# Rotary halves by DMA instead of by TensorE, and the index queries ahead of the first keys

## The chip, the cores and the metric

The kernel runs on the 8 cores of one Trainium2 chip. Each core has TensorE (PE; its weight loads are shown apart as PEld), VectorE (DVE), ScalarE (ACT), GpSimd (POOL) and SyncE (SP), which issues most DMAs; each engine works through its own list of instructions in order and is kept in step with the others by semaphores. The metric is the device time in microseconds of the slowest core.

## The reference

One inference step of a hybrid encoder trunk with a prompt of 1024 rows and 32 new sample rows behind a cache of 1024. One projection `x @ w_in` gives eight heads of forgetting attention (fq, fk, fv and a forget gate), eight query heads and two key heads of sparse attention (dq, dk, dv), and an indexer of four query heads and one key (iq, ik, and weights iw). The sparse queries and keys and the index queries and keys get a partial rotary embedding: of each head of 64 dimensions the first 16 are turned in two halves of 8,

```
x1, x2 = x[..., :8], x[..., 8:16]
[x1 * cos - x2 * sin, x2 * cos + x1 * sin, x[..., 16:]]
```

The indexer's score of a query and a key is the sum over its heads of iw times relu(iq . ik); the 256 best admissible keys of each query are attended by the sparse heads. Both attention groups feed one output projection, a layer norm, a gated FFN and a second layer norm. Keys, values, gates and index keys are outputs too.

## The kernel before

Each core computes all keys and values (1056 rows, laid out as 128 dimensions on the partitions by 1056 columns) and the queries, attention and FFN of its own 128 prompt rows and 4 sample rows. Everything is written out by hand: each engine's list is one Python function, and its order is the order of the text.

The projection goes by units of 128 output columns, numbered by `UNITS`: ik and dk in step with the arriving x (the first stage), then fk0, iq0, iq1, fk1 and so on, the query units fq and dq last. A unit of keys or values is 8 k-steps of 9 products (`keys`, L993 to L995: x and the weight are both split into a high and a low part, three products for each of three column thirds). A query unit is 8 plain products over the core's own 132 columns (`queries`, L1012). Weights come through a ring of three places, issued by SP in the order of the units (`load`); ACT makes the high part (`split_high`), POOL the low part (`split_low`; DVE does it for the first three units), and ACT copies the sums out of PSUM (`keys_out`, `queries_out`, counted by `unit_out`).

A rotary result is `x * cos + turned(x) * sin`, where `turned` puts each half in the other's place, with a minus on one. TensorE makes it by a product with a constant matrix:

- ik: `turn_ik`, three thirds between the k-steps of fk0, with two products each (L1023 copies ik to both halves of the partitions, L1024 turns it); DVE combines them with the tables (L1454 to L1457).
- iq: one product over both units (L1095); DVE combines (L1463 to L1471) and raises `iq_ready`.
- dk: `turn_dk` (L1053), three thirds behind the index logits; ACT copies them out (L688), POOL combines (L888 to L891).
- dq: `rotate_queries` (L1265), between the transposes `turn(2)` and `turn(3)` of the attention; ACT copies out (L763), POOL combines (L925 to L934) and raises `dq_ready`.

The index logits (`index_logits`, six steps, L1039 to L1045) are woven with the k-steps of fk1. ACT takes each through a relu, DVE sums them into a score and then searches the 256th largest value of each row in 32 rounds.

The attention goes over 18 items, fox heads first, then the sparse heads, with the sample's items between. `qk` makes logits, DVE's `softmax_max` adds the mask and takes the maximum, ACT's `exp`, TensorE's `turn` (transposes), copies by ACT and DVE, `weigh`. ACT's list around the change reads: exp(5), turned_out(4), `split_dq`, `split_dk`, exp(6), turned_out(5), sums_out(0). `split_dq` (L775) waits for `dq_ready`, `split_dk` (L770) casts dk; POOL then makes the low parts of both, which the first logits of the sparse heads, `qk(9)` (L1145), wait for. TensorE's list there reads: turn(5), qk(7), turn(6) (which waits for exp(6)), weigh(1), qk(9).

SP's list behind the query units: the loads of dq1 to dq3 (which wait for the places of fq0 to fq2), const_second, the four caches of the sample (past_fk, past_fv, past_dk, past_dv), the store of the sample's mask to DRAM (L552), a wait until it has landed, five DMAs that spread it over heads (L558), and then `load_2`, the weights of the output projection and the FFN.

Of the kernel before, what the change touches and what calls it, by code (L numbers as in the profile page):

```python
# [12 lines left out]
F32 = mybir.dt.float32  # L13
# [3 lines left out]
ALU = mybir.AluOpType  # L17
# [3 lines left out]
P = 128  # L21
# [36 lines left out]
UNITS = ["ik", "dk", "fk0", "iq0", "iq1", "fk1", "fk2", "fk3", "fv0", "fv1", "fv2", "fv3", "dv",  # L58
# [12 lines left out]
PIECES = [slice(0, 2), slice(2, KD)]  # L71
X_STEPS = KD + 2
# [19 lines left out]
USERS = {4: [("unit", "dq0"), ("rotary", 0), ("logits", FOX_S), ("turn", FOX_S), ("logits", DSA_S), ("group", 4), ("group", 5), ("pick", FOX_S), ("pick", DSA_S), ("group", 8)],  # L92
         7: [("unit", "dq3"), ("rotary", 0), ("group", 0), ("group", 1), ("group", 2), ("group", 3), ("group", 6), ("group", 7)]}
# [29 lines left out]
def build(nc, d):  # L123
    from contextlib import ExitStack
    with ExitStack() as ctx:
# [10 lines left out]
        eps = at("eps", [P, 1], F32)  # L136
        early_root = at("early_root", [P, 1], F32)
# [54 lines left out]
        dk_turn = Places(nc, mask_at, mask_at + 4 * ROWS)("dk_turn", [P, ROWS], F32)  # L192
# [108 lines left out]
        dk_turned, v_turned, dq_turned, iw_done = sem("dk_turned"), sem("v_turned"), sem("dq_turned"), sem("iw_done")  # L301
        iw_flipped, iw_rows_out, ik_copied = sem("iw_flipped"), sem("iw_rows_out"), sem("ik_copied")
# [5 lines left out]
        gate_act, log_done, relu_done, dk_out = sem("gate_act"), sem("log_done"), sem("relu_done"), sem("dk_out")  # L308
        v_out, dq_out, exp_done, eT_first, inv_out = sem("v_out"), sem("dq_out"), sem("exp_done"), sem("eT_first"), sem("inv_out")
# [68 lines left out]

        def thirds(ap):
            return ap.rearrange("p (c n) -> p c n", c=3)  # L380
# [34 lines left out]
        def wait_bank(eng, bank, me):  # L415
# [7 lines left out]
            elif kind == "rotary":  # L423
                eng.wait_ge(dq_out, 2)
# [12 lines left out]
        def _(sp):  # L437
# [40 lines left out]
            sp.dma_start(xo[:, :, :], d["x_own"]).then_inc(own_loaded, 16)  # L478
            load(3)
            load(4)  # L480
            sp.dma_start(w_iw[:, :, :], d["w_iw"]).then_inc(small_loaded, 16)
            sp.dma_start(b_forget[HD:HD + HEADS, :], d["b_forget"]).then_inc(small_loaded, 16)
            load(5)
# [3 lines left out]
            sp.dma_start(mask[:, 0:SEQ], d["admissible"]).then_inc(adm_loaded, 16)  # L487
            load(6)
            sp.wait_ge(ik_turned, 3)
            sp.dma_start(ikff[0:HEADS, 0:PAST], d["past_logfT"]).then_inc(gates_loaded, 16)  # L490
            sp.wait_ge(ik_out, 3)
# [14 lines left out]
            sp.dma_start(d["dkT"], dkT[:, :]).then_inc(stored, 16)  # L506
            sp.dma_start(mask[:, 0:SEQ], d["causal"]).then_inc(causal_loaded, 16)
# [47 lines left out]
            for cut in range(CUTS):  # L555
                for cols, keys in ((slice(0, CUT), slice(cut * CUT, (cut + 1) * CUT)), (slice(CUT, CUT + NEW), slice(PAST, KEYS_S)))[:1 + (cut == 0)]:
                    of_row = d["mask_s"][:, keys].unsqueeze(0).broadcast_to((HEADS, OS, cols.stop - cols.start))
                    sp.dma_start(mask_s[cut * SAMPLE_ROWS:(cut + 1) * SAMPLE_ROWS, cols], of_row).then_inc(mask_s_loaded, 16)  # L558

# [12 lines left out]
        def _(act):  # L572
# [93 lines left out]
            nc.scalar.copy(iw_spread[:, :], pp[:, 7, 272:272 + IDX_H]).then_inc(iw_spread_out, 1)  # L666

            act.wait_ge(x_lo_done, X_STEPS)
            for n in range(INDEX_STEPS):
# [3 lines left out]
                elif n == 1:  # L673
# [3 lines left out]
                    split_high(4)  # L677
# [21 lines left out]
            nc.scalar.activation(gate[gates, :], gate[gates, :], ACT.Ln, bias=1.0).then_inc(log_done, 1)  # L699
            split_high(6)  # L700
            act.wait_ge(gate_step, 1)
            nc.scalar.activation(gate[gates, :], ikff[gates, :], ACT.Copy, scale=-1.0).then_inc(logf_done, 1)
            keys_out("fk2", kT[:, 2, :])
# [55 lines left out]
            def turned_queries_out():  # L759

                act.wait_ge(dq_turned, 1)
                for half, bank in enumerate((4, 7)):
                    nc.scalar.copy(dq_turn[:, 2 * half:2 * half + 2, :].rearrange("p a n -> p (a n)"), pp[:, bank, 0:2 * OWN]).then_inc(dq_out, 1)  # L763

# [23 lines left out]
            turned_queries_out()  # L788
# [70 lines left out]
        def _(pool):  # L859

            for place, value in ((mean_of[:, :], 1.0 / D), (fq_s[:, :, :], 0.0), (dq_s[:, :, :, :], 0.0),
                                 (eps[:, :], LN_EPS), (cand[:, :], 0), (iq_s[:, :], 0.0)):
                nc.gpsimd.memset(place, value).then_inc(zeroed, 1)

# [22 lines left out]
            pool.wait_ge(tables_loaded, 64)  # L887
# [1057 lines left out]
```

## Time and profile before

| | |
|---|---|
| median of 3 runs | 391.85 us (391.69 to 392.27) |
| profiled execution, its own time | 393.22 us |
| span of its slowest core (core 6) | 391.4 us (all cores: 386.7 to 391.4) |
| granted TensorE clock, mean of a core | 0.983 to 0.999 |
| DMA | 70.24 MB, 179 GB/s over the span |

The span runs from the first to the last instruction on a core. The profile's page gives each engine's busy share, the chain of work that ended last, the costliest groups of instructions and the DMA issues; the trace behind it answers by time, engine, line and tile. L followed by a number is a line of the kernel before. Times in rows are microseconds from the span's start; the granted clock is a share of 2.4 GHz.

### The profile page before, as it was taken

What the parts mean: (1) busy time and instruction counts of PE and PEld (TensorE: products, weight loads), DVE (VectorE), ACT (ScalarE), POOL (GpSimd) and SP (SyncE); (2) the same over time, 40 slices, a digit from 0 to 9 for tenths busy, and PEclk for the clock granted to TensorE, in tenths of its full rate; (3) what the DMA queues carried; (4) which work ended last, traced back from release to release, by engine and by line L of the source; (5) the groups of instructions that cost most, each with busy time, mean ns of one, the idle gap of its engine ahead of it and who ended that gap; (6) DMA issues with size and microseconds to landing.
All of it is one profiled execution on the core that took longest, in us unless ns stands there. A gap on an engine that the chain in (4) does not pass through costs nothing.

```text
span 391.4 us, 7372 instructions; the slowest of 8 cores (386.7 to 391.4 us)
## 1 busy us (share of the span) xinstructions
PE 375.4 (96%) x2991; PEld 346.1 (88%) x2991; DVE 186.2 (48%) x621; ACT 112.9 (29%) x210; POOL 51.4 (13%) x58
## 2 busy tenths in 40 slices
PE   6799999999999999999999979999999999999993
PEld 5699797689999999997768759999999999999992
DVE  1560311279999999995666762345100000001116
ACT  3542021464511341144665642114100000200003
POOL 0000020249713222000260300000000000000000
PEclk9899999999999999999999998999999999999998
DMA  7999024400563335039910771699999988881001
GB/s 167 331 277 267 26 44 151 123 3 1 180 262 111 109 115 176 0 118 305 335 33 2 267 269 61 213 319 330 332 339 328 342 323 275 274 270 44 2 2 56
DMA packets 20842, 70.24 MB, mean 179 GB/s; under 512 B 3392, under 2 KB 4672, under 8 KB 20552
## 3 DMA queue, kind: packets, MB, share of 16 engines
q1 hardware_dynamic: 20776, 69.70, 54.9%
q8 instruction: 24, 0.39, 0.4%
q10 hardware_dynamic: 32, 0.07, 0.1%
q14 instruction: 10, 0.08, 0.1%
HBM read 63.39 MB, written 6.37 MB: 178 GB/s over the span
## 4 chain that ended last, share of the span: by engine, by line
PE 92%; DVE 3%; DMA 2%; issue 1%; SPq 1%; ACT 0%; DVEq 0%
PE pp L1321 34%; PE pp L993 11%; PE pp L995 11%; PE pp L994 11%; PE pp L1012 5%; PE pp L1212 4%; PE pp L1245 4%; DMA x_raw<-in_xT 2%; PE pp L1156 2%; PE pp L1145 2%; PE pp L1070 1%; PE pp L1039 1%; PE pp L1337 1%; DVE probs L1612 1%; PE pp L1023 1%
## 5 line engine op out<-in xcount | busy, mean ns | idle before, releaser
L993 PE MATMUL pp<-x_hi,w_hi 128*128 128x352 f32 (+1 forms) x264 | 88.7, 336 | 4.6 <-DVE x_lo L1434 2.5
L995 PE MATMUL pp<-x_hi,w_lo 128*128 128x352 f32 (+1 forms) x264 | 85.5, 324 | 0.0
L994 PE MATMUL pp<-x_lo,w_hi 128*128 128x352 f32 (+1 forms) x264 | 85.5, 324 | 0.0
L993 PEld LDWEIGHTS pp<-x_hi,w_hi 128*128 128x128 f32 (+1 forms) x264 | 48.9, 185 | 12.6 <-issue 6.8
L1321 PE MATMUL pp<-hT,w 128*128 128x132 f32 x512 | 58.1, 276 | 0.0
L1321 PEld LDWEIGHTS pp<-hT,w 128*128 128x128 f32 x512 | 57.8, 190 | 0.0
L994 PEld LDWEIGHTS pp<-x_lo,w_hi 128*128 128x128 f32 (+1 forms) x264 | 49.1, 186 | 0.6
L995 PEld LDWEIGHTS pp<-x_hi,w_lo 128*128 128x128 f32 (+1 forms) x264 | 48.9, 185 | 0.5
L1511 DVE TENSOR_SCALAR_CACHE_REDUCE rank<-score,cand 128x1024 f32<-128x1024 f32 x33 | 42.0, 1274 | 0.0
L1321 PE MATMUL pp<-acts,w 128*128 128x132 f32 x308 | 35.0, 276 | 0.0
L1832 DVE TENSOR_TENSOR acts<-silu,pp 128x132 f32<-128x132 f32 x19 | 5.6, 293 | 61.6 <-PE pp L1321 61.6
L1321 PEld LDWEIGHTS pp<-acts,w 128*128 128x128 f32 x308 | 34.8, 190 | 0.0
L868 POOL TENSOR_TENSOR w_lo<-w_raw,w_hi 128x1024 fp32r<-128x1024 f32 x8 | 19.8, 2476 | 58.5 <-ACT w_hi L578 58.5
L855 ACT ACTIVATE silu<-pp 128x132 f32<-128x132 f32 x19 | 5.3, 280 | 60.3 <-PE pp L1321 60.3
L733 ACT ACTIVATE probs<-probs,stats 128x1024 f32<-128x1024 f32 (+2 forms) x18 | 20.1, 1119 | 2.5 <-DVE stats L1612 2.2
L1212 PEld LDWEIGHTS pp<-const_first,probs 128*128 128x128 f32 x136 | 15.0, 143 | 4.9 <-issue 2.9
L838 ACT ACTIVATE squares<-centred 128x264 f32<-128x264 f32 x8 | 3.1, 423 | 55.1 <-DVE centred L1763 40.9
L1212 PE MATMUL pp<-const_first,probs 128*128 128x128 f32 x136 | 18.9, 283 | 0.0
L1744 DVE SCALAR_TENSOR_TENSOR pre_norm<-hT,pp 128x132 f32<-128x132 f32 x8 | 2.3, 292 | 34.8 <-PE pp L1321 34.8
L1625 DVE COPY eT<-pp 128x512 f32<-128x512 f32 x16 | 11.0, 688 | 12.2 <-PE pp L1212 12.0
L1012 PEld LDWEIGHTS pp<-x_own,w_raw 128*128 128x128 f32 x128 | 14.9, 190 | 0.6 <-issue 0.6
L1012 PE MATMUL pp<-x_own,w_raw 128*128 128x132 f32 x128 | 15.3, 277 | 0.0
(257 smaller groups left out, 514.9 us busy)
## 6 DMA issues: line engine op xcount, KB each, us to landing
w<-in_w_late SPq DMA_DIRECT2D x43, 512.0 KB, 10.6
w_raw<-in_w_in SPq DMA_DIRECT2D x17, 512.0 KB, 5.3
w<-in_w_down SPq DMA_DIRECT2D x14, 512.0 KB, 4.7
w_raw<-in_w_late SPq DMA_DIRECT2D x9, 512.0 KB, 8.4
x_raw<-in_xT SPq DMA_DIRECT2D x7, 528.0 KB, 11.3
w<-in_w_down SPq DMA_DIRECT2D x7, 384.0 KB, 5.1
out_fkT<-fox_kT SPq DMA_DIRECT2D x4, 528.0 KB, 9.8
out_fvT<-vT SPq DMA_DIRECT2D x4, 528.0 KB, 2.9
```

Source lines behind the costliest of these rows:

```text
L733: nc.scalar.activation(probs_of(n), probs_of(n), ACT.Exp, scale=-1.0, bias=nmax[:, n:n + 1], accum_out=rsum[:, n:n + 1]).then_inc(exp_done, 1)
L868: nc.gpsimd.tensor_tensor(w_lo[s % RING][:, :, :], raw_of(i)[:, :, :], f32(w_hi[s % RING][:, :, :]), ALU.subtract)\
L993: nc.tensor.matmul(out, hi[:, k, 0:cols], x_hi[:, k, rows], start=k == 0, stop=False)
L994: nc.tensor.matmul(out, hi[:, k, 0:cols], x_lo[:, k, rows], start=False, stop=False)
L995: mm = nc.tensor.matmul(out, lo[:, k, 0:cols], x_hi[:, k, rows], start=False, stop=k == KD - 1)
L1012: mm = nc.tensor.matmul(pp[:, b, query_cols(i)], raw_of(i)[:, k, :], xo[:, k, :], start=k == 0, stop=k == KD - 1)
L1145: mm = nc.tensor.matmul(logits_of(n + half)[:, ks], q_part[part, h // 2, :], key_part[part, ks], start=t == 0, stop=t == 2)
L1212: mm = nc.tensor.transpose(pp[:, 5 + b // 4, b % 4 * P:(b % 4 + 1) * P], e[:, b * P:(b + 1) * P], ident)
L1245: mm = nc.tensor.matmul(pp[half * HD:(half + 1) * HD, bank, 0:P], v, eT[slot_of(m)][:, b, :], start=b == 0, stop=b == KB - 1)
L1321: mm = nc.tensor.matmul(out, w_2[slot_2(j)][:, k - k0, :], right_k, start=start and k == k0, stop=stop and k == k1 - 1)
L1511: return did(nc.vector.tensor_scalar(rank[:, :], score[:, :], value[:, 0:1], 0.0, op, ALU.add, accum_out=count[:, 0:1]))
L1625: nc.vector.tensor_copy(eT[slot_of(n)][:, 4:8, :].rearrange("p b n -> p (b n)"), pp[:, 6, :]).then_inc(eT_second, 1)
```

## The change

The products that turn halves go. Four DMAs per tensor move each group of 8 partitions into the other's place, from the copied-out tile into a tile that was set to zero before (`swap_halves`); the sign that the matrix carried is put into the sine tables by DVE once (`sign`, `signed`). For ik two more DMAs put it into both halves of the partitions (`ik_twice`). ACT issues the four DMAs of ik, SP all others. POOL combines dk ahead of `split_low(3)` instead of behind `split_low(5)`. The units iq0 and iq1 and iw are computed directly behind the first stage, ahead of fk0, and the six steps of the index logits are woven into the last three k-steps of fk0 and the first three of fk1. SP's list is reordered to fit: constants and x_own before the weights, the tables behind them. The dsa queries' DMAs stand in SP's list behind the mask's five DMAs and ahead of `load_2`.

```diff
-UNITS = ["ik", "dk", "fk0", "iq0", "iq1", "fk1", "fk2", ...
+UNITS = ["ik", "dk", "iq0", "iq1", "fk0", "fk1", "fk2", ...
+INDEX_AT = 5
...
+        def swap_halves(eng, to, source, signal):
+            for head in range(0, P, HD):
+                for row in (0, HALF):
+                    eng.dma_start(to[head + row:head + row + HALF, :], source[head + HALF - row:head + 2 * HALF - row, :]).then_inc(signal, 16)
...
# SP
-            load(2)
             sp.dma_start(first[:, :], d["const_first"]).then_inc(first_loaded, 16)
+            sp.dma_start(xo[:, :, :], d["x_own"]).then_inc(own_loaded, 16)
+            for i in range(2, 5):
+                load(i)
+            sp.dma_start(w_iw[:, :, :], d["w_iw"]).then_inc(small_loaded, 16)
+            sp.dma_start(b_forget[HD:HD + HEADS, :], d["b_forget"]).then_inc(small_loaded, 16)
             for table, place in (("key_cos", key_cos), ("key_sin", key_sin)):
...
             sp.dma_start(mask[:, 0:SEQ], d["admissible"]).then_inc(adm_loaded, 16)
+            sp.wait_ge(unit_out, U["ik"] + 1)
+            for head in range(0, P, HD):
+                sp.dma_start(ik_twice[head:head + HD, :], ikff[0:HD, :]).then_inc(ik_turned, 16)
+            sp.wait_ge(unit_out, U["dk"] + 1)
+            sp.wait_ge(turn_zeroed, 3)
+            swap_halves(sp, dk_turn, dkT, dk_turned)
+            sp.wait_ge(unit_out, U["iq1"] + 1)
+            swap_halves(sp, *(... for tile in (iq_turn, iq_raw)), iq_turned)
+            load(5)
             load(6)
-            sp.wait_ge(ik_turned, 3)
+            sp.wait_ge(ik_turned, 96)
...
                     sp.dma_start(mask_s[cut * SAMPLE_ROWS:(cut + 1) * SAMPLE_ROWS, cols], of_row).then_inc(mask_s_loaded, 16)
+            sp.wait_ge(unit_out, len(UNITS))
+            sp.wait_ge(turn_zeroed, 4)
+            swap_halves(sp, *(... for tile in (dq_turn, dq_raw)), dq_turned)
             for j in range(UNITS_2):
                 load_2(j)
# ACT
             split_high(2)
             keys_out("ik", ikff)
+            act.wait_ge(x_lo_done, X_STEPS)
+            act.wait_ge(turn_zeroed, 1)
+            act.wait_ge(unit_out, U["ik"] + 1)
+            for head in range(0, P, HD):
+                for row in (0, HALF):
+                    act.dma_start(ik_turn[head + row:head + row + HALF, :], ikff[HALF - row:2 * HALF - row, :]).then_inc(ik_turned, 16)
             keys_out("dk", dkT)
-            keys_out("fk0", kT[:, 0, :])
-            split_high(3)
             queries_out("iq0")
             queries_out("iq1")
...
+            split_high(3)
             for n in range(INDEX_STEPS):
...
-            keys_out("fk1", kT[:, 1, :])
-            for c in range(3):
-                act.wait_ge(dk_turned, c + 1)
-                nc.scalar.copy(dk_turn[:, c * TC:(c + 1) * TC], pp[:, 6 + c % 2, 0:TC]).then_inc(dk_out, 1)
-                if c == 1:
-                    split_high(5)
+            keys_out("fk0", kT[:, 0, :])
+            split_high(4)
+            split_high(5)
...
             turned_out(2)
-            turned_queries_out()
             turned_out(3)
# POOL
-            split_low(3)
-            split_low(4)
-            split_low(5)
-            pool.wait_ge(dk_out, 3)
+            pool.wait_ge(dk_turned, 64)
+            pool.wait_ge(signed, 2)
             nc.gpsimd.tensor_tensor(dkT[:, :], dkT[:, :], key_cos[:, :], ALU.mult).then_inc(pool_step, 1)
...
+            split_low(3)
+            split_low(4)
+            split_low(5)
...
-            pool.wait_ge(dq_out, 2)
+            pool.wait_ge(dq_turned, 64)
# TensorE
-            keys("fk0", [0, 1, 2])
-            turn_ik(0)
-            keys("fk0", [3])
-            turn_ik(1)
-            keys("fk0", [4])
-            turn_ik(2)
-            keys("fk0", [5, 6, 7])
             queries("iq0")
             queries("iq1")
...
-            nc.tensor.matmul(pp[:, 6, 0:2 * OWN], rot, iq_raw[...], start=True, stop=True).then_inc(iq_turned, 1)
...
+            keys("fk0", range(2, INDEX_AT))
             for n in range(INDEX_STEPS):
                 index_logits(n)
-                keys(*(("fk1", [n + 3]) if n + 3 < KD else ("fk2", [0])))
-            turn_dk(0)
-            turn_dk(1)
-            keys("fk2", [1, 2])
-            turn_dk(2)
-            keys("fk2", range(3, KD))
+                keys(*(("fk0", [n + INDEX_AT]) if n + INDEX_AT < KD else ("fk1", [n + INDEX_AT - KD])))
+            keys("fk1", range(INDEX_STEPS + INDEX_AT - KD, KD))
+            keys("fk2", range(KD))
...
             turn(2)
-            rotate_queries()
             turn(3)
# DVE
+            did(nc.vector.tensor_scalar(spare_sign[:, :], first[:, C_ROT:C_ROT + P], -1.0, 0.0, ALU.mult, ALU.add, accum_out=sign[:, :]))
+            settled()
+            nc.vector.tensor_scalar(first[:, C_SIN:C_SIN + OWN], first[:, C_SIN:C_SIN + OWN], sign[:, :], None, ALU.mult).then_inc(signed, 1)
             dve.wait_ge(tables_loaded, 64)
+            nc.vector.tensor_scalar(key_sin[:, :], key_sin[:, :], sign[:, :], None, ALU.mult).then_inc(signed, 1)
+            dve.wait_ge(signed, 2)
+            dve.wait_ge(ik_turned, 96)
+            did(nc.vector.tensor_tensor(ikT[:, :], ik_twice[:, :], key_cos[:, :], ALU.mult))
+            did(nc.vector.tensor_tensor(ik_turn[:, :], ik_turn[:, :], key_sin[:, :], ALU.mult))
+            settled()
+            nc.vector.tensor_tensor(ikT[:, :], ikT[:, :], ik_turn[:, :], ALU.add).then_inc(ik_out, 1)
...
-            dve.wait_ge(iq_turned, 1)
+            dve.wait_ge(iq_turned, 64)
```

## Rows read from the trace of the kernel before

**Rows 1.** The page: busy time of the engines, and the chain's shares by engine.
```profile
PE 375.4 (96%) x2991; PEld 346.1 (88%) x2991; DVE 186.2 (48%) x621; ACT 112.9 (29%) x210; POOL 51.4 (13%) x58
...
PE 92%; DVE 3%; DMA 2%; issue 1%; SPq 1%; ACT 0%; DVEq 0%
```

**Rows 2.** Stretches: busy us (instructions) of PE, PEld, DVE, ACT, POOL; clock, DMA share, GB/s.
```profile
36.90:90.00 53.10, 53.06 (x295) 42.29 (x295) 17.71 (x36) 17.84 (x29) 11.82 (x9) 1.00 0.25 72
```

**Rows 3.** The chain of waits: shares of 40 to 86 us, and one piece (start, us).
```profile
by line: PE pp L993 23.3%; PE pp L995 18.1%; PE pp L994 18.0%; PE pp L1039 9.2%; PE pp L1012 7.8%; PE pp L1023 5.4%; PE pp L1091 4.1%; PE pp L1045 4.0%; PE pp L1024 3.9%; PE pp L1053 3.9%; PE pp L1095 1.0%; PE pp L1102 0.7%; PE pp L1041 0.4
...
191.31 0.89 PE pp L1265 x4
```

**Rows 4.** Timeline of PE, early: start us, us, line, tiles, count.
```profile
42.74 0.43 PE L993 MATMUL pp<-x_hi,w_hi 128*128 128x352 f32 x1
43.01 0.32 PE L994 MATMUL pp<-x_lo,w_hi 128*128 128x352 f32 x1
43.17 0.32 PE L995 MATMUL pp<-x_hi,w_lo 128*128 128x352 f32 x1
...
53.34 3.76 PE L1012 MATMUL pp<-x_own,w_raw 128*128 128x132 f32 x32
```

**Rows 5.** Timeline of SP: issue start us, us of issue, line, tensor, count.
```profile
14.56 0.60 SPq L478 DMA_DIRECT2D x_own<-in_x_own  x1
...
171.85 1.29 SPq L440 DMA_DIRECT2D w_raw<-in_w_in  x3
...
177.27 0.33 SPq L552 DMA_DIRECT2D scratch_mask_s<-score_sample  x1
198.03 3.58 SPq L558 DMA_DIRECT2D mask_sample<-scratch_mask_s  x5
```

**Rows 6.** DMA issues: count, KB each, median us from issue to landing.
```profile
x_own<-in_x_own SPq DMA_DIRECT2D x1, 528.0 KB, 20.5
...
relu_spread<-scratch_relu_s SPq DMA_DIRECT2D x4, 16.5 KB, 2.5
...
scratch_mask_s<-score_sample SPq DMA_DIRECT2D x1, 16.5 KB, 20.7
```

**Rows 7.** Timeline of POOL; in brackets idle before and its releaser.
```profile
40.03 0.23 POOL L874 TENSOR_SCALAR forget_minus<-b_forget 8x1 f32<-8x1 f32 x1 [38.78 <-DMA b_forget<-in_b_forget]
...
86.13 2.52 POOL L888 TENSOR_TENSOR dsa_kT<-dsa_kT,key_cos 128x1056 f32<-128x1056 f32 x1 [0.16 <-ACT dk_turn L688]
...
193.04 1.32 POOL L925 TENSOR_TENSOR dq_raw<-dq_raw,const_first 128x528 f32<-128x528 f32 x1 [11.55 <-ACT dq_turn L763]
...
197.11 0.44 POOL L934 COPY dq_sample<-dq_raw 64x16 f32<-64x16 f32 x2
```

**Rows 8.** Timeline of ACT.
```profile
27.03 1.05 ACT L578 CAST w_hi<-w_raw 128x1024 fp32r<-128x1024 f32 x1 [1.36 <-DMA w_raw<-in_w_in]
35.58 1.15 ACT L602 COPY ik_and_forget<-pp 72x352 f32<-72x352 f32 x3 [7.50 <-PE pp L995]
...
197.58 0.62 ACT L775 CAST dq_hi<-dq_raw 128x512 fp32r<-128x512 f32 x1 [0.58 <-POOL dq_sample L934]
198.11 1.05 ACT L770 CAST dk_hi<-dsa_kT 128x1024 fp32r<-128x1024 f32 x1
199.81 1.18 ACT L733 ACTIVATE probs<-probs,stats 128x1056 f32<-128x1056 f32 x1 [0.65 <-DVE stats L1612]
```

**Rows 9.** Timeline of PE, at turn(6) and the first dsa logits.
```profile
202.21 1.09 PE L1212 MATMUL pp<-const_first,probs 128*128 128x128 f32 x8
...
205.46 0.50 PE L1145 MATMUL pp<-dk_hi,dq_hi 64*128 64x512 f32 x2
```

**Rows 10.** Stretches of core 6 and of core 3, behind the same idle step.
```profile
233.40:237.40 4.00, 3.92 (x39) 3.59 (x40) 0.53 (x3) 0.00 (x0) 0.00 (x0) 0.64 0.73 296
...
229.00:233.00 4.00, 2.26 (x38) 2.24 (x38) 2.13 (x7) 1.05 (x2) 0.00 (x0) 1.00 0.92 285
```

**Rows 11.** Timeline of DVE.
```profile
25.71 1.26 DVE L1434 TENSOR_TENSOR x_lo<-x_raw,x_hi 128x1056 fp32r<-128x1056 f32 x1 [1.52 <-ACT x_hi L593]
```

More of the change, by code:

```diff
@@ L55 @@
 CUT = PAST // CUTS
-UNITS = ["ik", "dk", "fk0", "iq0", "iq1", "fk1", "fk2", "fk3", "fv0", "fv1", "fv2", "fv3", "dv",
+UNITS = ["ik", "dk", "iq0", "iq1", "fk0", "fk1", "fk2", "fk3", "fv0", "fv1", "fv2", "fv3", "dv",
          "fq0", "fq1", "fq2", "fq3", "dq0", "dq1", "dq2", "dq3"]
@@ L89 @@
 FOX_S, DSA_S = ITEMS.index(("fox_s", 0)), ITEMS.index(("dsa_s", 0))
-USERS = {4: [("unit", "dq0"), ("rotary", 0), ("logits", FOX_S), ("turn", FOX_S), ("logits", DSA_S), ("group", 4), ("group", 5), ("pick", FOX_S), ("pick", DSA_S), ("group", 8)],
-         7: [("unit", "dq3"), ("rotary", 0), ("group", 0), ("group", 1), ("group", 2), ("group", 3), ("group", 6), ("group", 7)]}
+USERS = {4: [("unit", "dq0"), ("logits", FOX_S), ("turn", FOX_S), ("logits", DSA_S), ("group", 4), ("group", 5), ("pick", FOX_S), ("pick", DSA_S), ("group", 8)],
+         7: [("unit", "dq3"), ("group", 0), ("group", 1), ("group", 2), ("group", 3), ("group", 6), ("group", 7)]}
 C_IDENT, C_ROT, C_DUP, C_DUPROT, C_COS, C_SIN = 0, P, 2 * P, 3 * P, 4 * P, 4 * P + OWN
@@ L558, in _ @@
                     sp.dma_start(mask_s[cut * SAMPLE_ROWS:(cut + 1) * SAMPLE_ROWS, cols], of_row).then_inc(mask_s_loaded, 16)
+            sp.wait_ge(unit_out, len(UNITS))
+            sp.wait_ge(turn_zeroed, 4)
+            swap_halves(sp, *(tile.rearrange("p a n -> p (a n)") for tile in (dq_turn, dq_raw)), dq_turned)
             for j in range(UNITS_2):
@@ L699, in _ @@
             nc.scalar.activation(gate[gates, :], gate[gates, :], ACT.Ln, bias=1.0).then_inc(log_done, 1)
+            keys_out("fk1", kT[:, 1, :])
             split_high(6)
@@ L757, in sums_out @@
                 nc.scalar.copy(inv_rows[:, :], pp[:, banks[q], P:2 * P]).then_inc(inv_out, 1)
[L759 to L763, printed above, removed]
             def split_dk():
@@ L863, in _ @@
                 nc.gpsimd.memset(place, value).then_inc(zeroed, 1)
+            for tile in (ik_turn[:, :], iq_turn[:, :, :]):
+                nc.gpsimd.memset(tile, 0.0).then_inc(turn_zeroed, 1)
+            pool.wait_ge(x_lo_done, X_STEPS)
+            nc.gpsimd.memset(dk_turn[:, :], 0.0).then_inc(turn_zeroed, 1)
+            pool.wait_ge(turn_zeroed, 3)
             def split_low(s):
@@ L1013, in queries @@
                 mm.then_inc(unit_done, 1)
-            def turn_ik(c):
-                if c == 0:
-                    pe.wait_ge(unit_out, U["ik"] + 1)
-                    pe.wait_ge(first_loaded, 16)
-                else:
-                    pe.wait_ge(ik_out, c)
-                rows = ikff[0:HD, c * TC:(c + 1) * TC]
-                nc.tensor.matmul(pp[:, 6, 0:TC], first[0:HD, C_DUP:C_DUP + P], rows, start=True, stop=True)
-                nc.tensor.matmul(pp[:, 7, 0:TC], first[0:HD, C_DUPROT:C_DUPROT + P], rows, start=True, stop=True).then_inc(ik_turned, 1)
-            rot = first[:, C_ROT:C_ROT + P]
             def index_logits(n):
@@ L1034, in index_logits @@
                     pe.wait_ge(relu_done, n)
+                if n == 1:
+                    pe.wait_ge(ik_out, 1)
                 if n >= 2:
@@ L1046, in index_logits @@
                 mm.then_inc(logits_done, 1)
-            def turn_dk(c):
-                if c == 0:
-                    pe.wait_ge(relu_done, INDEX_STEPS)
-                if c == 2:
-                    pe.wait_ge(dk_out, 1)
-                nc.tensor.matmul(pp[:, 6 + c % 2, 0:TC], rot, dkT[:, c * TC:(c + 1) * TC], start=True, stop=True).then_inc(dk_turned, 1)
             ident = first[:, C_IDENT:C_IDENT + P]
@@ L1092, in _ @@
             mm.then_inc(iw_done, 1)
-            keys("fk1", [0])
-            pe.wait_ge(unit_out, U["iq1"] + 1)
-            nc.tensor.matmul(pp[:, 6, 0:2 * OWN], rot, iq_raw[:, :, :].rearrange("p a n -> p (a n)"), start=True, stop=True).then_inc(iq_turned, 1)
+            keys("fk0", [0])
+            pe.wait_ge(first_loaded, 16)
             pe.wait_ge(iw_rows_out, 1)
@@ L1258, in pick @@
                 mm.then_inc(picked, 1)
-            def rotate_queries():
-                pe.wait_ge(unit_out, len(UNITS))
-                for half, bank in enumerate((4, 7)):
-                    wait_bank(pe, bank, ("rotary", 0))
-                    mm = nc.tensor.matmul(pp[:, bank, 0:2 * OWN], rot, dq_raw[:, 2 * half:2 * half + 2, :].rearrange("p a n -> p (a n)"),
-                                          start=True, stop=True)
-                mm.then_inc(dq_turned, 1)
             queries("dq0")
```

51 lines of the change are left out of this document (19 added, 32 removed).

## The prediction

> **What bounds the kernel now.** I read the page first: TensorE has matmuls in flight for 96% of the span, and 92% of the chain that ended last is its own work [rows 1]. The view by stretches then shows no gap worth naming while the queries, fk0, the index logits and fk1 run, from 36.9 to 90 us [rows 2]. So every product taken out of TensorE's stream there is time won, and every wait put into it is time lost. The third view is the chain of waits, which prices the products that leave [rows 3]. The last is the timelines of SP, POOL, ACT and PE around 172 to 206 us, where the last rotary result is made [rows 5 to 9].
>
> **What goes: the products.** Between 40 and 86 us the chain gives 5.4% to L1023, 3.9% to L1024, 3.9% to L1053 and 1.0% to L1095: 14.2% of 46 us, 6.5 us [rows 3]. The first product of a block of keys that follows such a group starts 0.27 us before the second (42.74 to 43.01), where inside a block products follow each other every 0.16 us (43.01 to 43.17) [rows 4]. Four blocks lose this restart, 0.4 us. All of it lies ahead of the query units, so TensorE reaches the end of fq2 6.9 us sooner. The rotation of the dsa queries, L1265, is 0.9 us more [rows 3], but it lies behind fq2 and counts only if nothing waits there.
>
> **What is added early.** All times here are on the clock of the execution shown, with TensorE starting iq0 at 36.9 us, where fk0 starts now. TensorE then needs 3.7 us for the 32 products of iq0 and iq1, half of that for the 16 of iw [rows 4] and five k-steps of fk0 at 9 times 0.16 us, with some 0.6 us of small transposes: it is at the first index logits at 50.2 us. Three things have to be there.
>
> Weights. x_own was issued at 14.56 and landed 20.5 us later, at 35.1, with w of one unit, the constants and the tables ahead of it, 2.6 MB behind x [rows 5, 6]. In the new order the constants, x_own and three units, 2.6 MB, end with fk0's weights, so these land near 35.1; the far bound is 40.0, when b_forget was there, which stood behind two more units [rows 7]. iq0 and iq1 land before that.
>
> The ACT order. split_high(2) for fk0 now stands ahead of the copy of ik, which until now ran at 35.6 [rows 8]. With 35.1 and one cast of 1.05 [rows 8] the copy comes at 36.2, 0.6 us late, and its reader has slack; four DMAs of some 0.35 us, the dk copy and the iq copies follow, to 41. SP sends the dk halves (four DMAs) and then iq's, at some 0.4 us of issue each, between the 0.33 of the mask store and the 0.72 of one of the five broadcasts behind it [rows 5], to 43.3, and the last lands 2.5 us later [rows 6], 45.8. VectorE meanwhile makes ikT in three operations of 1.26 us [rows 11]; the iq rotation has a quarter of the columns in three operations and two small copies, under 2 us: iq_ready at about 47.7, 2.5 us before TensorE asks. That slack is the cover. With weights at 40.0 everything behind slides by 4.9 and 2.4 us of stall appear; TensorE is also held at fk0 itself, whose two casts would end at 42.3, against 42.5. So this step costs 0 to 2.4 us; I take 0, since the row nearest in bytes is x_own's. A lower end below 0 is excluded: TensorE has no idle here to give back.
>
> fk1. POOL now makes dk (three operations of 2.5 us [rows 7]) ahead of split_low(3). The dk halves land near 44, POOL ends the split near 54, and TensorE asks for fk1 at 58: hidden, with 4 us of cover. From there ACT's and POOL's steps come earlier than now, and the search on VectorE starts some 15 us earlier; since it now ends before the first fox logits, that moves nothing on the path.
>
> **What is added late: the step that decides.** The halves of the dsa queries are moved by four DMAs at the end of SP's list up to load_2, behind the mask_s DMAs. Three loads of query weights follow fq2 (171.85), then 5.4 MB of constants and caches, then the store of the sample mask at 177.27; that store is 16.5 KB and lands only after 20.7 us, because it stands behind the caches, and SP goes on at 198.03 and issues five broadcasts until 201.6 [rows 5, 6]. None of this changes its place relative to fq2; the earlier end of the search does not help, since the store already waits for the queue and not for the search. So the four swaps go out from 201.6 at some 0.4 us each, and the last lands about 2.5 us after its issue (relu_spread's row, as small and issued by SP too) [rows 6]: 205.3. I bound that by 1.5 and 4 us, an estimate around this row for a transfer of the same 16.5 KB from SBUF. POOL then needs what it needs now, from 193.04 to 197.55 [rows 7], 4.5 us: dq_ready at 209.8, against 197.55.
>
> Now the wait. ACT stands in split_dq at that place of its list (197.58), with split_dk and exp(6) behind it [rows 8]. exp(6) started at 199.81; now it starts after two casts, 0.53 and 1.05 us from start to start, at 211.4, which is 11.6 us later, and runs 1.18 us and a read-out, to 212.7. TensorE's next step is turn(6), which needs exp(6): it stood at 202.21 [rows 9] and would be at 201.2 without the rotation. It now starts at about 212.8. VectorE stands in finish(0), which waits for ACT's copy behind exp(6), so all three slide together; dk_lo and dq_lo on POOL are ready at 215.1, just ahead of the first dsa logits (205.46 in the trace). Nothing hides this: TensorE's list is in order, and behind turn(6) stand only steps that need it.
>
> The price of restarting. After 2.4 us without a matmul the slowest core ran the next 4 us at a granted clock of 0.64, a mean of its two levels of 1.2 and 2.4 GHz; core 3, after the same idle step, kept 1.00 [rows 10]. At the low level the 3.25 us from turn(6) to the first dsa logits would stretch by some 1.7 us, of which 1.1 are hidden by VectorE's two maxima, which arrive 11.6 us late too. So the delay at the dsa logits is 11.6 to 12.2 us; I take 12.2, by the row of the slowest core. The Trainium skill (TensorE: Matmul & The Clock Gate, What's actually happening) says that the throttled state is the default and that activity releases it; by that rule every core would restart low and the sum is the one with 12.2, by core 3's row the one with 11.6.
>
> The Trainium skill (DMA: Bandwidth & Descriptors, Anatomy of one DMA) puts the fixed cost of one small DMA at about 2.0 us; by that the swaps would land at 204.8 and the sum would be half a microsecond less. The row of 2.5 us decides here.
>
> **Sum.** -6.9 (products and restarts ahead of fq2) +12.2 (the dsa query halves) + 0 (early stage) = +5.3 us. The profiled execution took 393.22 us with a span of 391.4, 1.4 us above the median of 391.85. I put the difference on the median: 397.1 us.
>
> **Rivals.**
> (a) The caches are through earlier, so that SP is free when dq3 is copied out. The decisive point: for ACT to go on at 197.6 as now, the swaps must land at 193, and SP must have passed the mask store by 186, 12 us sooner than the row. Then the whole saving stays, 6.9 + 0.9 = 7.8 us, and the time is 384.0, faster. For it: the store's bytes are few. Against: SP's list is in order and the store's 20.7 us are those of the bytes ahead of it.
> (b) Half of that: the mask store passes 5 us earlier, and the stall equals the saving: 391.9, no change. The same evidence speaks against it.
> (c) The early stage stalls as well, because fk0's weights land late and the copy of ik stands behind their cast: +2.4, and up to 3 more if SP's ten small issues cost 0.7 us each, as the broadcasts do, instead of 0.4, which with late weights nothing covers: 399 to 402, of which I count 401 in. For it: the transfers of the first stage already fill the queue to 40 us. Against: the byte count above.
> (d) My forecast with the lower ends: landing 1.5 us, no low clock: -6.9 + 10.6 = +3.7, 395.5; with landing after 4 us: +6.8, 398.6.
>
> **Chances.** Forecast with its own range 395.5 to 398.6: 0.69; (c) 0.18; (a) 0.09; (b) 0.04. A difference of 0.2%, 0.8 us, is what a measurement can tell from none. So faster 0.09, same 0.04, slower 0.87. The range 394.6 to 401.0 takes in the forecast and (c), a little below the lower end for a landing that is faster than any row, and leaves out (a) and (b).
>
> **What would show it.** In the trace after: no rows of L1023, L1024, L1053, L1095, L1265 products; TensorE at fq2's end some 7 us earlier; POOL's first dq operation at fq2's end plus 33 us where it is now plus 21; an idle stretch of 10 to 12 us on TensorE ahead of turn(6), released by ACT's exp, and ACT idle for as long ahead of dq_hi, released by POOL. Wrong would be: the swaps landing before 195 on the old clock, or an idle stretch under 7 us there. A gap between fk0 and the first index logits over 1 us would show (c).

## The result

The changed kernel takes 408.83 us (median of four executions, 407.54 to 409.73) against 392.06 for the kernel before (391.69 to 392.33): 1.0425 times as long, with a 95% interval of 1.041 to 1.0441. Each ratio, here and below, is to executions of the kernel before that were measured beside that run. The forecast was 397.1 with a range of 394.6 to 401.0. The direction was right and the size was not: the change costs 16.8 us instead of 5.3.

### The profile after

Three stretches tell where the time went: the first stage (until TensorE starts fk0 in the kernel before, iq0 in the changed one), the middle from there to SP's issue of the three query weights that fq2 frees, and the late part from that issue to the end. A row holds the stretch, its length, and the busy time of PE (instructions), PEld, DVE, ACT and POOL, then clock, DMA share and GB/s. Kernel before, core 6, on the marks of [rows 2, 5]:

```profile
36.90:171.85 134.95, 134.91 (x837) 123.80 (x837) 97.12 (x391) 42.42 (x65) 38.19 (x21) 1.00 0.31 101
171.85:391.40 219.55, 209.25 (x1979) 193.66 (x1977) 75.39 (x216) 56.05 (x126) 12.46 (x27) 0.98 0.64 213
```

Changed kernel, core 5, the slowest:

```profile
35.54:174.47 138.93, 129.32 (x818) 120.20 (x817) 111.92 (x401) 41.84 (x66) 40.76 (x21) 0.96 0.35 109
174.47:406.50 232.03, 210.31 (x1975) 194.53 (x1974) 70.45 (x204) 55.12 (x124) 12.36 (x27) 0.96 0.62 202
```

The late part grew by 12.5 us. The middle, which should have shrunk by 6.9, grew by 4.0: on TensorE it now has 9.6 us without a matmul (138.93 less 129.32), where there were none. The first stage is 1.4 us shorter on this core. The spans differ by 15.1 us; the rest of the 16.5 between the two profiled executions (409.73 and 393.22) lies outside them.

The view of waits names what TensorE waited for (total us, times, longest us). The two largest:

```profile
PE pp L1206 <- ACT probs L757: 10.5, 1, 10.5
PE pp L1057 <- DVE iq_sample L1454: 9.3, 1, 9.3
```

The first is the predicted one, turn(6) for exp(6). The second, the index logits for iq_ready, was priced at 0. The chain of waits leads back from it (start, us, what):

```profile
38.84 1.96 ACTq L682
...
40.83 4.27 DMA ik_turn<-ik_and_forget
```

and from there to VectorE's timeline:

```profile
45.19 1.26 DVE L1438 TENSOR_TENSOR idx_kT<-ik_twice,key_cos 128x1056 f32<-128x1056 f32 x1 [5.70 <-DMA ik_turn<-ik_and_forget]
...
47.66 3.39 DVE L1441 TENSOR_TENSOR idx_kT<-idx_kT,ik_turn 128x1056 f32<-128x1056 f32 x1
50.97 2.64 DVE L1446 TENSOR_TENSOR iq_turn<-iq_turn,const_first 128x264 f32<-128x264 f32 x1
53.53 2.63 DVE L1447 TENSOR_TENSOR iq_raw<-iq_raw,const_first 128x264 f32<-128x264 f32 x1
56.20 2.45 DVE L1449 TENSOR_TENSOR iq_rotated<-iq_raw,iq_turn 128x264 f32<-128x264 f32 x1
```

An operation on 264 columns takes twice as long here as one on 1056 columns in [rows 11]. POOL's timeline shows what runs beside it:

```profile
47.11 2.81 POOL L906 TENSOR_TENSOR dsa_kT<-dsa_kT,key_cos 128x1056 f32<-128x1056 f32 x1 [9.90 <-DMA dk_turn<-dsa_kT]
49.89 3.43 POOL L907 TENSOR_TENSOR dk_turn<-dk_turn,key_sin 128x1056 f32<-128x1056 f32 x1
53.40 2.47 POOL L909 TENSOR_TENSOR dsa_kT<-dsa_kT,dk_turn 128x1056 f32<-128x1056 f32 x1
55.84 2.52 POOL L890 TENSOR_TENSOR w_lo<-w_raw,w_hi 128x1024 fp32r<-128x1024 f32 x1
```

The ends fall in step, as if the two engines took turns. VectorE's operation of 47.66 ends at 51.05, 1.1 us after POOL's first (49.92); the three on iq end at 53.61, 56.16 and 58.65, each 0.3 us after a POOL operation (53.32, 55.87, 58.36). POOL's second is itself 0.9 us longer than in [rows 7].

In the late part the rows answer those of [rows 5, 7 to 9] as forecast. Timelines of SP, POOL, ACT and, for both waits, PE, core 5:

```profile
174.47 1.29 SPq L450 DMA_DIRECT2D w_raw<-in_w_in  x3
...
199.84 3.52 SPq L576 DMA_DIRECT2D mask_sample<-scratch_mask_s  x5
203.46 2.67 SPq L389 DMA_DIRECT2D dq_turn<-dq_raw  x4
```

```profile
207.65 1.29 POOL L949 TENSOR_TENSOR dq_raw<-dq_raw,const_first 128x528 f32<-128x528 f32 x1 [23.74 <-DMA dq_turn<-dq_raw]
```

```profile
212.11 0.62 ACT L793 CAST dq_hi<-dq_raw 128x512 fp32r<-128x512 f32 x1 [12.48 <-POOL dq_sample L958]
```

```profile
59.08 3.57 PE L1057 MATMUL pp<-past_ik,iq_sample 128*16 128x512 f32 x4 [9.29 <-DVE iq_sample L1454]
...
194.81 1.06 PE L1206 MATMUL pp<-const_first,probs 128*128 128x128 f32 x8 [0.87 <-DVE eT L1608]
...
215.42 1.94 PE L1206 MATMUL pp<-const_first,probs 128*128 128x128 f32 x8 [10.51 <-ACT probs L757]
```

The line of 194.81 is turn(3), in front of which the rotation of the dsa queries stood. It starts 20.34 us behind the issue for fq2 (174.47); in the kernel before it started 20.33 behind (192.18 less 171.85), with the rotation done. So the 0.9 us of that product were not won: without it TensorE waits as long for VectorE's copy of the transposes.

Behind both large waits TensorE runs at a lower clock: the eight products of turn(6) take 1.94 us instead of the 1.09 of [rows 9]. By the stretches:

```profile
59.00:63.00 4.00, 3.92 (x6) 0.84 (x7) 0.03 (x1) 0.31 (x1) 0.00 (x0) 0.56 0.47 131
...
215.00:219.00 4.00, 3.58 (x23) 3.20 (x25) 3.34 (x10) 1.88 (x4) 3.39 (x5) 0.50 0.00 2
```

Granted clocks of 0.56 and 0.50 mean that the 4 us ran almost or wholly at 1.2 GHz, the lower of the two levels.

### The profile page after: what moved, and what is told of

The parts are those of the page before. It is cut to its first block, busy times and chain, and to the rows that moved or that the text cites. A ratio compares the mean times of both kernels' runs of the same rounds, so it can differ in the third digit from the quotient of the medians.

```text
span 406.3 us, 7341 instructions; the slowest of 8 cores (402.2 to 406.5 us)
## 1 busy us (share of the span) xinstructions
PE 369.4 (91%) x2967; PEld 342.7 (84%) x2967; DVE 195.0 (48%) x619; ACT 110.4 (27%) x205; POOL 57.3 (14%) x62
## 4 chain that ended last, share of the span: by engine, by line
PE 76%; DMA 9%; DVE 5%; SPq 3%; issue 2%; ACT 1%; POOL 1%; ACTq 1%; DVEq 0%; POOLq 0%
PE pp L1305 33%; PE pp L1017 10%; PE pp L1018 9%; PE pp L1019 9%; DMA scratch_mask_s<-score_sample 5%; PE pp L1239 3%; PE pp L1206 3%; DMA x_raw<-in_xT 2%; DMA ik_turn<-ik_and_forget 2%; PE pp L1139 2%; PE pp L1035 1%; PE pp L1075 1%; PE pp L1051 1%; PE pp L1321 1%; ACTq L682 1%
## 5 line engine op out<-in xcount | busy, mean ns | idle before, releaser
L1017 PE MATMUL pp<-x_hi,w_hi 128*128 128x352 f32 (+1 forms) x264 | 87.3, 331 | 3.1 <-DVE x_lo L1415 2.4
L1206 PE MATMUL pp<-const_first,probs 128*128 128x128 f32 x136 | 20.1, 295 | 11.5 <-ACT probs L757 10.5
L1206 PEld LDWEIGHTS pp<-const_first,probs 128*128 128x128 f32 x136 | 16.0, 150 | 16.2 <-ACT probs L757 12.4
L1035 PEld LDWEIGHTS pp<-x_own,w_raw 128*128 128x128 f32 x128 | 14.9, 190 | 0.6 <-issue 0.6
```

The costliest lines, as they stand in the source:

```text
L1017: nc.tensor.matmul(out, hi[:, k, 0:cols], x_hi[:, k, rows], start=k == 0, stop=False)
L1035: mm = nc.tensor.matmul(pp[:, b, query_cols(i)], raw_of(i)[:, k, :], xo[:, k, :], start=k == 0, stop=k == KD - 1)
L1206: mm = nc.tensor.transpose(pp[:, 5 + b // 4, b % 4 * P:(b % 4 + 1) * P], e[:, b * P:(b + 1) * P], ident)
```

## The experiments

The first four change one thing each in the changed kernel. Theory A: POOL's dk and VectorE's ik and iq hold each other up. Its rival B: the DMAs that write SBUF at that time slow VectorE.

### POOL waits for the index queries (e1)

```
+            pool.wait_ge(iq_ready, 1)
             pool.wait_ge(dk_turned, 64)
             ...
             nc.gpsimd.tensor_tensor(dkT[:, :], dkT[:, :], key_cos[:, :], ALU.mult).then_inc(pool_step, 1)
```

> POOL's three operations on dk wait until VectorE has finished the index queries (one wait added, nothing else). Theory A: VectorE's third operation on ikT and its three on iq, all with two inputs in SBUF, are held up because POOL works on dk beside them (3.39, 2.64, 2.63 and 2.45 us where 1.26 and three of about 0.4 are the work). Then ikT's third operation returns to about 1.3 us, the three on iq to about 0.4 us each, iq_sample is ready 8 us sooner, TensorE's 9.3 us of idle time ahead of the index logits fall to 1 to 2.5 us, and the time is 400 to 401.5 us (it keeps up to 1.6 us of a new wait for split_low(3) ahead of fk1). Rival B: VectorE is slow because the DMAs of weights and caches write SBUF at that time, and POOL has nothing to do with it: the same four operations stay at 2.4 to 3.4 us, TensorE waits 9 us and the time stays at 408 to 409 us.

Measured: 400.33 us, 1.0214 of before (1.0174 to 1.0253). VectorE's timeline, core 2:

```profile
47.56 1.26 DVE L1442 TENSOR_TENSOR idx_kT<-idx_kT,ik_turn 128x1056 f32<-128x1056 f32 x1
48.73 0.43 DVE L1447 TENSOR_TENSOR iq_turn<-iq_turn,const_first 128x264 f32<-128x264 f32 x1
49.08 0.43 DVE L1448 TENSOR_TENSOR iq_raw<-iq_raw,const_first 128x264 f32<-128x264 f32 x1
49.54 0.43 DVE L1450 TENSOR_TENSOR iq_rotated<-iq_raw,iq_turn 128x264 f32<-128x264 f32 x1
```

The four operations are back at 1.26 and 0.43 us, while the DMAs are those of the changed kernel: B falls, A stands. One wait on an engine that is not the bound gives 8.5 us; it holds back POOL's split for fk1 as well, which stands behind dk. What is left ahead of the index logits is 2.4 us on this core, less on the others.

### POOL's dk in quarters (e2)

```
+            for c in range(4):
+                cols = slice(c * quarter, (c + 1) * quarter)
+                nc.gpsimd.tensor_tensor(dkT[:, cols], dkT[:, cols], key_cos[:, cols], ALU.mult).then_inc(pool_step, 1)
             ...
```

> POOL's three operations on dk are cut into quarters of 264 columns, twelve operations instead of three, at the same place. Both readings of theory A have POOL and VectorE in each other's way. If one of them holds SBUF for a whole instruction and the other waits for its end (A1), each of VectorE's operations waits at most for a quarter (about 0.65 us) plus its own work, so the three on iq end in about 3 to 3.5 us instead of 7.7, TensorE's idle time ahead of the index logits falls from 9.3 to 4 to 5.5 us, and the time is 403.5 to 405.5. If the two share a bandwidth and both run slower while they overlap (A2), the length of the instructions does not matter: 9 to 9.5 us and 408 to 409. Rival B (the DMAs slow VectorE): the same as A2.

Measured: 403.53 us, 1.0285 (1.0254 to 1.0317). VectorE and then POOL, core 5:

```profile
48.02 0.81 DVE L1453 TENSOR_TENSOR iq_turn<-iq_turn,const_first 128x264 f32<-128x264 f32 x1
48.76 0.98 DVE L1454 TENSOR_TENSOR iq_raw<-iq_raw,const_first 128x264 f32<-128x264 f32 x1
49.77 0.85 DVE L1456 TENSOR_TENSOR iq_rotated<-iq_raw,iq_turn 128x264 f32<-128x264 f32 x1
```

```profile
45.81 4.53 POOL L909 TENSOR_TENSOR dsa_kT<-dsa_kT,key_cos 128x264 f32<-128x264 f32 x4 [10.96 <-DMA dk_turn<-dsa_kT]
```

The same bytes in shorter instructions: VectorE's operations on iq, 2.45 to 2.64 us before, now take 0.81 to 0.98, and POOL pays, with 4.53 us for what took 2.81. So what sets the delay is the length of the neighbour's instruction, not what the two move together: A1. The wait ahead of the index logits is 2.6 to 4.4 us on the eight cores, a little below the 4 to 5.5 expected.

The Trainium skill (SBUF — State Buffer, Who interferes with whom) says that a VectorE instruction with two SBUF inputs contends with a GpSimd instruction that reads SBUF, and that the port pair the two share is an exclusive lock. These traces agree: 2.45 to 2.64 us beside whole operations of POOL, under 1 beside quarters, 0.43 alone.

### The dsa queries turned by TensorE again (e3)

```
-            swap_halves(sp, *(tile.rearrange("p a n -> p (a n)") for tile in (dq_turn, dq_raw)), dq_turned)
...
+            turned_queries_out()
...
+                    mm = nc.tensor.matmul(pp[:, bank, 0:2 * OWN], first[:, C_DUP:C_DUP + P], dq_raw[:, 2 * half:2 * half + 2, :].rearrange("p a n -> p (a n)"),
+                                          start=True, stop=True)
```

> The dsa queries alone are turned as in the kernel before (one product of the exchange matrix per pair on TensorE, two copies by ACT, no DMAs behind SP's mask store); dk, ik and iq stay with DMAs. Theory: the wait of turn(6) for exp(6), 10.5 us, and the slower products behind it, about 1.5 us, come from these four DMAs alone, and 0.9 us of products come back: TensorE has no idle stretch over 1 us ahead of turn(6), and the time falls by 11 to 12 us to 396.5 to 398 us, that is by what the early wait leaves above the kernel before (-6.9 + 9.3 + 1.7 = +4.1, 396). The early wait of 9.3 us ahead of the index logits stays as it is. Rival: the early wait has moved the late stage against the caches, so that the late wait is partly its consequence and something else (the fox samples' mask, the caches) is late in its place: then less than 6 us are gained, 403 us or more.

Measured: 396.21 us, 1.01 (1.0072 to 1.0127), 12.6 us less than the changed kernel. No wait of turn(6) for exp(6) is left; the late part is 218.0 to 219.7 us on the eight cores, as before. The early wait stays (7.8 to 11.3 us). The late wait comes from the four DMAs alone, and the early wait does not depend on it. The rotation's product is back without lengthening the late part, as it stands where TensorE otherwise waits 0.9 us.

### exp(6) ahead of the splits (e4)

```
-            split_dq()
-            split_dk()
             exp(6)
             turned_out(5)
             sums_out(0)
+            split_dq()
+            split_dk()
```

> Only ACT's order is changed: exp(6), the read-out of turn(5) and the copy of the first sums go ahead of the splits of dq and dk. Theory: what is late is dq itself, and the next reader of it on TensorE, the first dsa logits qk(9) some 3.3 us behind turn(6), takes the wait: the wait of turn(6) disappears, one of about 8 to 9 us appears ahead of the first dsa logits, and the time falls by 1 to 2.5 us, to 406.5 to 408. Rival: the wait is made by ACT's order alone, the keys and queries could come late without harm because fox work stands ahead of them: the time falls by 8 us or more, to 400 or less.

Measured: 407.12 us, 1.0387 (1.0364 to 1.0409). The wait has moved, core 6:

```profile
PE pp L1139 <- POOL dq_lo L963: 10.1, 1, 10.1
```

It now stands ahead of the first dsa logits, 7.0 to 10.1 us over the cores. Reordering ACT gains 1.7 us: the queries themselves are late, not ACT.

### Both waits taken out (b_tensor_and_wait)

The order on POOL (wait for iq_ready, split_low(3), then dk), the dsa queries by TensorE, and one constant:

```
-INDEX_AT = 5
+INDEX_AT = 7
```

which puts the index logits behind seven k-steps of fk0 instead of five.

> Three edits on the changed kernel: POOL waits for the index queries, then splits the low half of fk1's weights and only then turns dk (the wait of e1, with split_low(3) ahead of dk); the dsa queries are turned by TensorE (e3); and the index logits stand two k-steps of the keys later (INDEX_AT 7 instead of 5), 2.9 us of TensorE's work that needs none of the halves. Theory: both waits are then gone and what the change saves ahead of fq2 stays, 6.9 us: 392 - 6.9 = 385 us, faster than the kernel before, with no idle stretch of TensorE over 1.2 us that the kernel before does not have. Rival: there is a third cost that the two waits hide (the search of the dsa selection, the weights of later units or the caches become the bound once TensorE is earlier): a new wait of 3 us or more shows on TensorE and the time is 388 us or more.

Measured: 385.46 us (385.26 to 385.84), 0.9842 of before (0.9827 to 0.9856): faster than both kernels. Stretches of core 0:

```profile
34.64:162.92 128.28, 127.91 (x818) 120.09 (x817) 101.45 (x395) 40.72 (x62) 37.97 (x18) 1.00 0.38 117
162.92:382.50 219.58, 209.25 (x1979) 193.62 (x1977) 71.25 (x207) 55.93 (x126) 12.42 (x27) 0.99 0.65 213
```

The middle is 6.7 us shorter than before on this core (128.07, 6.9 us shorter, on four of the eight), the late part is equal to 0.03 us. So the products that left ahead of fq2 are worth what the prediction said, and no third cost hides behind the two waits.

### The mask's load behind the halves (b_mask_late)

Against the last kernel:

```
-INDEX_AT = 7
+INDEX_AT = 5
...
-            sp.dma_start(mask[:, 0:SEQ], d["admissible"]).then_inc(adm_loaded, 16)
...
             swap_halves(sp, *(tile.rearrange("p a n -> p (a n)") for tile in (iq_turn, iq_raw)), iq_turned)
+            sp.dma_start(mask[:, 0:SEQ], d["admissible"]).then_inc(adm_loaded, 16)
```

> As b_tensor_and_wait, but the index logits stay where the change put them (INDEX_AT 5), and the load of the admissible mask (0.5 MB, first read by VectorE behind the index queries) stands behind the iq halves in SP's list instead of ahead of ik's. It asks why VectorE's first ikT operation starts at 44 to 45 us, 6.6 us behind the last issue of ik's halves, where 2.5 us behind it was expected. Theory Q: the halves wait for the bytes of the first stage that still move (the DMA engines are fully busy until 41 us); with 0.5 MB less ahead of them, at about 190 GB/s, the first ikT operation starts about 2.5 us sooner against the start of iq0, and TensorE's wait ahead of the index logits, 2.4 us in e1, is under 0.5 us: 385 to 386 us. Rival I: the late landing is the four issues on ACT (4.4 us instead of 1.4) and a long latency of moves from SBUF to SBUF: the first ikT operation stays 11 us behind the start of iq0, TensorE waits 2 to 2.5 us, and the time is 387.5 to 389 us.

Measured: 389.64 us, 0.9944 (0.9929 to 0.9959): outside both forecasts. VectorE, ACT and the waits of PE, core 4, where iq0 starts at 35.47:

```profile
41.92 1.26 DVE L1453 TENSOR_TENSOR idx_kT<-ik_twice,key_cos 128x1056 f32<-128x1056 f32 x1 [4.71 <-DMA ik_turn<-ik_and_forget]
...
47.79 0.43 DVE L1461 TENSOR_TENSOR iq_turn<-iq_turn,const_first 128x264 f32<-128x264 f32 x1 [2.15 <-DMA iq_turn<-iq_raw]
```

```profile
54.16 1.04 ACT L600 CAST w_hi<-w_raw 128x1024 fp32r<-128x1024 f32 x1 [9.08 <-DMA w_raw<-in_w_in]
```

```profile
PE pp L1058 <- ACT relu_sample L698: 3.2, 1, 3.2
```

On the disputed point both theories have a part. Over the eight cores the first ikT operation stands 6.4 to 8.0 us behind the start of iq0 (6.5 on this core), against 8.5 to 10.2 in the last kernel. So the mask's bytes ahead of the halves made them late, by 1.6 us between the medians (7.5 and 9.1), where Q said 2.5. ACT's four issues still take 4.4 to 5.5 us, 3 us and more above the 1.4 of the prediction, and that part of I stands. The time follows neither. Now iq's halves come last, 1.3 us behind the end of SP's last issue (46.5), and the mask, now directly ahead of fk1's weights, pushes them back (their cast starts 16.0 to 20.4 us behind iq0 over the cores, 14.9 to 17.6 in the last kernel): ACT stands in split_high(3) until 55.2, and the index logits' second step waits for the relu behind it, up to 3.2 us.

### The swaps ahead of the mask's store (b_swap_before_store)

```
+            sp.wait_ge(unit_out, len(UNITS))
+            sp.wait_ge(turn_zeroed, 4)
+            swap_halves(sp, *(tile.rearrange("p a n -> p (a n)") for tile in (dq_turn, dq_raw)), dq_turned)
             sp.wait_ge(selected_s, 1)
             ...
             sp.dma_start(d["mask_s"].rearrange("r (j n) -> (r j) n", n=PART), score_s[:, :]).then_inc(mask_stored, 16)
```

> As b_tensor_and_wait, but the dsa queries stay with DMAs: their four swaps stand ahead of the store of the sample mask in SP's list, so that they are issued as soon as dq3 is copied out and not behind that store. Theory C (prediction's place, SP's list): issued about 18 us behind fq2's load, the four are out 2.7 us later, but on the same queue behind 5.4 MB of caches that land until 25 us behind the load of fq2; they land with the end of these, POOL's first dq operation comes about 25.5 us behind that load instead of 33, and turn(6) waits 3 to 4 us instead of 10.5: 388 to 389.5 us, still faster than before. Rival D: small transfers pass the caches, only the list's order held them back: they land 2.5 us behind their issue, no wait of TensorE over 1 us, 384 us. Rival E: the mask's store and its five broadcasts, now behind the swaps, are late in their place and the dsa samples wait: no gain over 392 us.

Measured: 391.48 us (389.54 to 393.85), 1.0001 (0.998 to 1.0022). SP and POOL, core 5:

```profile
180.92 2.69 SPq L389 DMA_DIRECT2D dq_turn<-dq_raw  x4
```

```profile
189.12 1.31 POOL L949 TENSOR_TENSOR dq_raw<-dq_raw,const_first 128x528 f32<-128x528 f32 x1 [17.07 <-DMA dq_turn<-dq_raw]
```

POOL goes on 26.2 us behind the issue for fq2 (162.90), where C said 25.5, and turn(6) waits 3.6 us on this core: in its mechanism C, not D. C's time of 388 to 389.5 was missed by 2 us; it had no term for the clock, and behind this wait TensorE's next 4 us ran at a granted 0.57. No wait for the mask shows, so E's reason falls too, yet its figure came out. TensorE's wait differs from core to core, from 0.9 to 3.6 us in this profile, and the slowest core sets the time; the profiled execution is the fastest of ten, and in the others the slowest core's span is up to 392.0 us. Why one core is later than another stays open.

### ACT issues the swaps (b_swap_by_act)

```
             queries_out("dq3")
+            ...
+            swap_halves(act, *(tile.rearrange("p a n -> p (a n)") for tile in (dq_turn, dq_raw)), dq_turned)
             turned_out(2)
```

> As b_swap_before_store, but ACT issues the four swaps itself, directly behind its copy of dq3, on its own queue; SP's list keeps the store and the broadcasts where they were. Theory C (bytes): another queue doesn't help much, since the caches fill the DMA engines until about 25 us behind fq2's load; the four issues cost ACT 2.7 to 4.5 us ahead of turned_out(2), of which 1 to 2 us reach TensorE, and turn(6) waits 2 to 4 us: 388 to 391 us. Rival F (a queue's own order decides): on a queue of its own the swaps land 2 to 3 us behind their issue, turn(6) does not wait and only ACT's issues cost: 385 to 386.5 us.

Measured: 388.67 us (387.63 to 391.87), 0.9931 (0.9909 to 0.9953). ACT and POOL, core 2:

```profile
180.57 3.11 ACTq L389 DMA_DIRECT2D dq_turn<-dq_raw  x4
```

```profile
188.38 1.32 POOL L949 TENSOR_TENSOR dq_raw<-dq_raw,const_first 128x528 f32<-128x528 f32 x1 [16.27 <-DMA dq_turn<-dq_raw]
```

On a queue of its own the last swap is seen 4.7 us behind the end of its issue, as the caches end; the mask's store, behind the caches on SP's queue, lands just then (SP goes on at 188.44). TensorE waits 1.9 to 2.4 us for the read-out behind ACT's issues, and for exp(6) at most 2.0. The halves are there 24.3 to 25.8 us behind the load of fq2 over the cores, and 23.5 to 26.2 in the last run: C holds, F falls. The median is 2.8 us below the last run's all the same; why is not shown.

The Trainium skill (DMA: Bandwidth & Descriptors, Queues, rings and completion order) says that the write that raises a semaphore lands only after every earlier write of that DMA engine, across its queues; this trace agrees, though one coincidence does not show that this is the cause.

## Why the prediction was wrong

**The products that leave: right.** 6.9 us predicted; in the kernel without the two waits the middle is 6.0 to 6.9 us shorter, on five of the eight cores by 6.8 or more. The 0.9 us of L1265, which rival (a) counts as won where nothing waits, were not to be had: in the changed kernel a wait of 0.9 us takes the product's place.

**The dsa query halves: right, in part by luck.** Predicted 12.2 us, 12.5 measured on the slowest core; taking them back to TensorE gained 12.6. POOL's first dq operation came 33.2 us behind the issue for fq2 (33 predicted), the idle stretch was 10.5 (10 to 12 predicted). Three sizes inside it were off and nearly cancel: SP was free 29.0 us behind the issue for fq2 instead of 29.8, its issues took 0.67 us each instead of 0.4, and the last swap was there 2.2 us behind the start of its issue (205.5 to 207.65) instead of 2.5. The 2.0 us that the prediction takes from the Trainium skill (DMA: Bandwidth & Descriptors, Anatomy of one DMA) are given there for DMAs issued by GpSimd; SP issued these. The low clock, taken by the row of the slowest core, came on every core: the eight products of turn(6) take 1.94 us on all eight, which agrees with the rule that the prediction cites.

**The early stage, costed at 0: the step that failed.** The middle part is 138.93 us where 128.07 is possible: 10.9 us, 9.3 of waiting and some 1.6 of lower clock behind it. The sentence that failed is "VectorE meanwhile makes ikT in three operations of 1.26 us [rows 11]; the iq rotation has a quarter of the columns in three operations and two small copies, under 2 us". From its first operation to the end VectorE took 13.8 us (45.19 to 59.03); with POOL out of the way 5.3 (45.09 to 50.35). The difference of 8.6 us is POOL's work on dk and the split behind it, which the prediction placed at the same time ("ends the split near 54") and looked at only for its own deadline, with 4 us of cover, not for its neighbour. The durations were right as durations of an engine alone.

The trace of before held a row that shows it. There VectorE adds up sample scores in three equal operations of 33 columns; one of them meets POOL's split of weights. The view of that line (shortest, median and longest, in ns), and POOL:

```profile
L1487 DVE SCALAR_TENSOR_TENSOR score_sample<-relu_spread,iw_spread,score_sample x3: 255/257/2446, 83.3 to 86.1; 128x33 f32<-128x33 f32 x3
```

```profile
83.59 2.38 POOL L868 TENSOR_TENSOR w_lo<-w_raw,w_hi 128x1024 fp32r<-128x1024 f32 x1 [10.94 <-ACT w_hi L578]
```

0.26 us alone, 2.45 beside POOL.

**The halves' landing: mis-sized in the same step.** Its numbers put ik's halves 4.4 us behind the start of iq0 (copy at 36.2 for 1.15, four issues of 0.35, landing 2.5) and iq's 8.9 behind (45.8). ik's came 9.6 behind. ACT's four issues took 4.7 us instead of 1.4 (the last begins at 40.83), and the last landed 4.3 us after it began; with the mask's bytes out of the way the halves came some 1.6 us sooner. Alone this would have cost the 0 to 2.4 us that are left with POOL waiting. Rival (c) has a term for slow small issues (SP's at 0.7 us; they took 0.62 to 0.73), but it hangs them on late weights, which did not come: fk0's cast began at 34.57, with 35.1 predicted for the landing. The other 8.5 us are in none of the rivals. The sign that was to show (c), a gap over 1 us ahead of the first index logits, did appear, for a cause that (c) does not name.

**fk1's cover: not as worked.** POOL's split ended 22.8 us behind the start of iq0 (58.36 less 35.54) instead of 17.1 (54 less 36.9), later than the 21.1 (58 less 36.9) at which TensorE was to ask. No wait shows here, with TensorE itself 9.3 us late. In e1, where the split ends 23.9 us behind the start of iq0 on core 0, five of the eight cores wait 0.3 to 0.7 us for it.

## What to carry to other kernels

Before an operation moves to an engine that has time, look at what runs beside it, not only at its own deadline: here POOL operations that were to have 4 us of cover of their own made VectorE's 5.3 us into 13.8, on the path. In a trace, a group of equal operations whose longest is ten times its median is worth one look at the neighbour's timeline. And a small transfer that was late behind large ones came no sooner on another queue; here the product of 0.9 us on TensorE, which stands in a wait, was cheaper than any of the three places tried for the four DMAs. Before a product is taken out of the stream, look whether something else waits in its place.

## What the runs showed of the hardware

- A two-input VectorE operation in SBUF on 264 columns: 0.43 us alone (e1), 2.45 to 2.64 beside POOL operations on 1024 to 1056 columns (changed kernel, core 5), 0.56 to 0.99 beside quarters of them (e2, all cores); POOL's own rose from 2.4 to as much as 3.45.
- The issue of a small DMA was not small: 0.62 to 0.73 us each on SP (changed kernel, core 5), 0.63 to 2.10 on ACT in the first stage (4.5 to 4.7 for four, on the eight cores of the changed kernel), 2.6 to 3.1 for four on ACT late in the kernel (b_swap_by_act).
- TensorE's wait for a result of small DMAs issued behind large transfers differs by over 2 us between the cores of one execution (0.9 to 3.6 in b_swap_before_store), where its wait for VectorE at mixT is 2.5 us on all eight.
- Behind idle stretches of 9.3 and 10.5 us the next 4 us of TensorE ran at a granted clock of 0.56 and 0.50 (changed kernel, core 5).
